# A sliding-window block's scores laid over the block before it, and the decode rows' residual and gates moved, in one layer of a hybrid decoder

## The edit

The attention's scores become 128 wide: ScalarE copies the scores of the block before to `s`, and VectorE lays the own block's scores over them where k <= q, with a predicated copy. The scale goes into the exponential. One transpose per head is left, and VectorE multiplies its result by two triangles of zeros and ones to get the two blocks for the values; ScalarE no longer evicts half of them. The decode rows' residual is added by a matmul with the identity and evicted by ScalarE instead of VectorE; the last tile's rank matmuls come ahead of the last slot sums; the decode gates are made ahead of the first expert. Semaphores of the overflow loop are shared with those of the experts (not shown).

```diff
-    c[:, C_BAND:C_BAND + P] = np.where(q > r, 0.0, -BIG)
-    c[:, C_BAND + P:C_BAND + 2 * P] = np.where(q <= r, 0.0, -BIG)
+    c[:, C_LOW:C_LOW + P] = q <= r
+    c[:, C_HIGH:C_HIGH + P] = r > q
...
-        s = sb("s", [P, NH, 2 * P])
+        flat_s = sb("s", [P, NH * 2 * P])[:, :]
+        s = flat_s[:, 0:NH * P].rearrange("p (h k) -> p h k", h=NH)
...
+        PAIRS_OUT = ((0, 3), (2, 5), (1, 4), (3, 6))
...
+        def act_before(act, tile):
+
+            for i, (h2, b) in enumerate(PAIRS_OUT):
+                act.wait_ge(scored, 4 * tile + (i + 5))
+                act.activation(s[:, 2 * h2:2 * h2 + 2, :], bank[b][:, :].rearrange("p (a w k) -> p a w k", a=2, w=2)[:, :, 0, :], ACT.Copy).then_inc(before, 1)
...
                 now(act, "smax", tile)
                 for hh in range(NH):
-                    act.activation(s[:, hh, :], s[:, hh, :], ACT.Exp, bias=top[:, 1, hh:hh + 1], accum_out=top[:, 2, hh:hh + 1])
+                    act.activation(s[:, hh, :], s[:, hh, :], ACT.Exp, scale=SCALE, bias=top[:, 1, hh:hh + 1], accum_out=top[:, 2, hh:hh + 1])
...
-                now(act, "ptm", tile)
-                last(act, "pv", tile)
-                act.activation(pT[:, 0, 0].rearrange("p a b -> p (a b)"), bank[4][:, :], ACT.Copy)
-                act.activation(pT[:, 0, 1].rearrange("p a b -> p (a b)"), bank[2][:, :], ACT.Copy).then_inc(S["pta"], 1)
...
                 act_z(act, tile + 1, n_next)
                 if n_next == P:
+                    act_before(act, tile + 1)
                     act_conv(act, tile + 1)
...
+            def act_rows_decode():
+                now(act, "woa wob", 8)
+                for c in range(4):
+                    ins = act.activation(st_raw[:, 256 * c:256 * c + 256], bank[0][32 * c:32 * c + DEC, 0:256], ACT.Copy)
+                    if c % 2 == 1:
+                        ins.then_inc(S[("hra", "hres")[c // 2]], 1)
...
             act_router(act, 7, P)
+            act_rows_decode()
             act_square(act, 8)
...
         def dve_residual(dve, i, c):
-            n, h = width(ORDER[i]), back(i)[0:width(ORDER[i]), 512 * c:512 * c + 512]
+            h = back(i)[:, 512 * c:512 * c + 512]
             now(dve, ("woa", "wob")[c], i)
-            if c == 0 and n == P:
+            if c == 0:
                 dve.wait_ge(back_in[ORDER[i] % 2], back_landed(ORDER[i]))
-            if c == 0 and n == DEC:
-                dve.wait_ge(late_in, 48)
-            if n == P:
-                ins = dve.tensor_tensor(h, h, bank[out_bank(i, c)][:, :], ALU.add)
-            else:
-                for q in range(2):
-                    piece = h[:, 256 * q:256 * q + 256]
-                    ins = dve.tensor_tensor(piece, piece, bank[0][64 * c + 32 * q:64 * c + 32 * q + n, 0:256], ALU.add)
+            ins = dve.tensor_tensor(h, h, bank[out_bank(i, c)][:, :], ALU.add)
             ins.then_inc(S[("hra", "hres")[c]], 1)
...
-                for i, (h2, b) in enumerate(((0, 3), (2, 5), (1, 4), (3, 6))):
-                    dve.wait_ge(scored, 4 * tile + (i + 5))
-                    ins = dve.scalar_tensor_tensor(
-                        out=s[:, 2 * h2:2 * h2 + 2, :], in0=bank[b][:, :].rearrange("p (a b) -> p a b", a=2), scalar=SCALE,
-                        in1=mask[:, :, :].rearrange("p a b -> p (a b)").unsqueeze(1).to_broadcast([P, 2, 2 * P]),
-                        op0=ALU.mult, op1=ALU.add)
+                if first:
+                    dve.memset(s[:, :, :], -BIG)
+                    dve.drain()
+                for i, (h2, b) in enumerate(PAIRS_OUT):
+                    if first:
+                        dve.wait_ge(scored, 4 * tile + (i + 5))
+                    else:
+                        dve.wait_ge(before, 4 * tile + (i - 3))
+                        dve.sem_inc(E_["free"], 1)
+                    ins = dve.copy_predicated(s[:, 2 * h2:2 * h2 + 2, :], con[:, C_LOW:C_LOW + P].bitcast(U32).unsqueeze(1).to_broadcast([P, 2, P]),
+                                              bank[b][:, :].rearrange("p (a w k) -> p a w k", a=2, w=2)[:, :, 1, :])
                 ins.then_inc(S["se"], 1)
...
-                dve.tensor_tensor(top[:, 0, :], top[:, 0, :], sink[:, :], ALU.max)
+                dve.scalar_tensor_tensor(out=top[:, 0, :], in0=top[:, 0, :], scalar=SCALE, in1=sink[:, :], op0=ALU.mult, op1=ALU.max)
...
                 now(dve, "ptm", tile)
                 last(dve, "pv", tile)
-                dve.tensor_copy(pT[:, 1, 0].rearrange("p a b -> p (a b)"), bank[3][:, :])
-                dve.tensor_copy(pT[:, 1, 1].rearrange("p a b -> p (a b)"), bank[7][:, :]).then_inc(S["ptb"], 1)
+                for kv in range(NKV):
+                    for blk, half in enumerate((con[:, C_HIGH:C_HIGH + P], tri)):
+                        ins = dve.tensor_tensor(pT[:, kv, blk], bank[(4, 7)[kv]][:, :].rearrange("p (r q) -> p r q", r=REP),
+                                                half.unsqueeze(1).to_broadcast([P, REP, P]), ALU.mult)
+                ins.then_inc(S["ptb"], 1)
                 dve_front_dt(dve, tile + 1, n_next)
 
                 now(dve, "ydm ecd xd z", tile)
...
-            dve_residual(dve, 8, 0)
-            dve_residual(dve, 8, 1)
             dve.wait_ge(T["slots"], 1)
             dve.tensor_scalar(slot_tab[:, 0:NE], bank[1][:, 0:NE], con[:, C_SLOT:C_SLOT + 1], None, ALU.add).then_inc(T["slots"], 1)
             dve.tensor_copy(gate_tab[:, 0:NE], bank[1][:, NE:2 * NE]).then_inc(T["slots"], 1)

...
-            def dve_late_gates():
-
-                dve_gates(dve, 8, DEC, slot_of(8))
-                dve.drain()
-                dve.tensor_tensor(late_chosen, flat_onehot[:, EARLY:PAIRS, :], flat_gate[:, EARLY:PAIRS].unsqueeze(2).to_broadcast([P, 2, NE]), ALU.mult)
-                dve_select(slice(EARLY, PAIRS), row_sel[2])
-                dve.wait_ge(T["slots"], 4)
-                dve.tensor_tensor(gate_tab[:, 0:NE], gate_tab[:, 0:NE], bank[5][:, 8 * NE:9 * NE], ALU.add).then_inc(T["slots"], 1)
+            dve_gates(dve, 8, DEC, slot_of(8))
+            dve.drain()
+            dve.tensor_tensor(late_chosen, flat_onehot[:, EARLY:PAIRS, :], flat_gate[:, EARLY:PAIRS].unsqueeze(2).to_broadcast([P, 2, NE]), ALU.mult)
+            dve_select(slice(EARLY, PAIRS), row_sel[2])
...
             dve_turned(0, 0)
-            dve_late_gates()
+            dve.wait_ge(T["slots"], 4)
+            dve.tensor_tensor(gate_tab[:, 0:NE], gate_tab[:, 0:NE], bank[5][:, 8 * NE:9 * NE], ALU.add).then_inc(T["slots"], 1)
             dve.wait_ge(dec_in, 16)
...
             for c in range(4):
-                ins = pe.matmul(bank[0][32 * c:32 * c + DEC, 0:256], mix[:, k, 0:DEC], w_out[:, k, 256 * c:256 * c + 256], start=k == 0, stop=k == KC - 1)
-                if k == KC - 1 and c % 2 == 1:
+                pe.matmul(bank[0][32 * c:32 * c + DEC, 0:256], mix[:, k, 0:DEC], w_out[:, k, 256 * c:256 * c + 256], start=k == 0, stop=False)
+
+        def pe_rows_decode(pe):
+
+            pe.wait_ge(late_in, 48)
+            for c in range(4):
+                ins = pe.matmul(bank[0][32 * c:32 * c + DEC, 0:256], ident[0:DEC, 0:DEC], st_raw[:, 256 * c:256 * c + 256], start=False, stop=True)
+                if c % 2 == 1:
                     ins.then_inc(S[("woa", "wob")[c // 2]], 1)
...
-                now(pe, "prob xtk cbm", tile)
+                now(pe, "prob", tile)
                 for kv in range(NKV):
-                    for blk in range(2):
-                        for r in range(REP):
-                            ins = pe.transpose(bank[(4, 2, 3, 7)[kv * 2 + blk]][:, r * P:(r + 1) * P], s[:, kv * REP + r, blk * P:(blk + 1) * P], ident)
+                    for r in range(REP):
+                        ins = pe.transpose(bank[(4, 7)[kv]][:, r * P:(r + 1) * P], s[:, kv * REP + r, :], ident)
                 ins.then_inc(S["ptm"], 1)
...
-                now(pe, "pta ptb vc", tile)
+                now(pe, "ptb vc", tile)
...
             pe_out(pe, 7, 1, rear)
-            for k in range(3):
+            for k in range(2):
                 pe_out_decode(pe, k)
             pe_turned(7)
-            for k in range(3, 5):
+            for k in range(2, 4):
                 pe_out_decode(pe, k)
             pe.wait_ge(T["lastT"], 1)
             pe_routed(7)
-            for k in range(5, KC):
+            for k in range(4, KC):
                 pe_out_decode(pe, k)
+            pe_rows_decode(pe)
             pe.wait_ge(T["part"], 1)
-            pe_choices(range(0, half), early, pairs, stop=False)
+            pe_choices(range(0, half - 2), early, pairs, stop=False)
+            pe_ranked(7)
+            pe_choices(range(half - 2, half), early, pairs, start=False, stop=False)
             pe.wait_ge(T["part"], 2)
             pe_choices(range(half, EARLY - 4), early, pairs, start=False, stop=False)
             pe.wait_ge(T["part"], 3)
             pe_choices(range(EARLY - 4, EARLY - 2), early, pairs, start=False, stop=False)
-            pe_ranked(7)
```

(71 more changed lines are left out.)

## The program it belongs to

```python
def swa_banded(q, k, v, sinks):          # prompt: blocks of 128 tokens
    kb, vb = with_prev(k), with_prev(v)  # each block sees itself and the block before
    rel = q_off - k_off                  # k_off = arange(256) - 128
    band = (rel >= 0) & (rel < 128)
    o = sink_attend(qb, kb, vb, band & in_seq, sinks)
...
def sink_attend(q, k, v, mask, sinks):
    s = where(mask, einsum(q, k) * 64 ** -0.5, -inf)
    m = maximum(max(s), sink)
    p = exp(s - m)
    return (p / (sum(p) + exp(sink - m))) @ v
...
def trunk_layer(x, ...):
    proj = rms_norm(x) @ w_in            # 1024 -> q | k | v | z | xBC | dt
    h = x + concatenate([attn, ssm]) @ w_out
    return h + hier_moe(rms_norm(h))     # top group of 4, then top 2 of its 8 experts
```

## The kernel as it stood

| | before |
|---|---|
| median of 3 runs | 754.74 us (754.73 to 756.13) |
| time of the profiled execution | 755.83 us |
| its span | 754.0 us |
| TensorE busy (share of the span) | 724.4 us (96%) |
| VectorE busy | 494.9 us (66%) |
| ScalarE busy | 272.3 us (36%) |
| GpSimd busy | 250.8 us (33%) |
| exponentials of the scores, L744 | 64 of 494 ns, 128x256 each |

### One profiled run, no edit

The page is one execution under the profiler, slowest core; times in us unless marked ns, Lnnn a source line. Parts: engine busy times, 40 slices in busy tenths (PEclk is TensorE's granted clock), DMA queues, the critical chain, the costliest instruction groups (busy, mean ns, idle before and its releaser), DMA issues. The chain is left out here.

```text
span 754.0 us, 13069 instructions
## 1 busy us (share of the span) xinstructions
PE 724.4 (96%) x4348; PEld 531.1 (70%) x4348; DVE 494.9 (66%) x1217; ACT 272.3 (36%) x655; POOL 250.8 (33%) x301
## 2 busy tenths in 40 slices
PE   4999999999999999999999999999699999999995
PEld 2958778685877868586546555555588888888884
DVE  2588979798896979889684557645545444444443
ACT  1345354544545454554443233221222222222221
POOL 1244133334413343431220013300345444444432
PEclk9999999999999999999999999999599999999998
DMA  9910301103030191103248778651269999999942
GB/s 307 380 50 1 115 1 59 56 1 114 0 113 0 58 262 53 59 0 96 82 148 283 241 282 289 235 223 57 86 208 337 330 333 324 340 335 332 344 94 41
DMA packets 58860, 125.66 MB, mean 167 GB/s; under 512 B 16188, under 2 KB 28508, under 8 KB 58668
## 3 DMA queue, kind: packets, MB, share of 16 engines
q1 hardware_dynamic: 47284, 99.94, 38.8%
q0 software_dynamic: 9216, 16.81, 9.7%
q10 hardware_dynamic: 2320, 8.42, 2.8%
HBM read 109.88 MB, written 33.12 MB: 190 GB/s over the span
## 5 line engine op out<-in xcount | busy, mean ns | idle before, releaser
L2133 PEld LDWEIGHTS bank<-w_arena 128*128 128x128 f32 x992 | 117.5, 195 | 15.6 <-issue 14.3
L2133 PE MATMUL bank<-w_arena 128*128 128x128 f32 x992 | 117.8, 278 | 0.9 <-ACT w_arena L870 0.9
L1798 PE MATMUL bank<-w_out_sb,mix_back 128*128 128x512 f32 x256 | 114.4, 596 | 0.0
L1798 PEld LDWEIGHTS bank<-w_out_sb,mix_back 128*128 128x128 f32 x256 | 47.0, 190 | 51.0 <-issue 50.9
L1740 PE MATMUL bank<-w_arena,tT 128*128 128x512 f32 (+1 forms) x192 | 73.5, 537 | 1.4 <-DVE tT L1067 1.4
L1740 PE MATMUL bank<-w_arena,xT 128*128 128x512 f32 (+1 forms) x192 | 71.6, 526 | 0.0
L1083 DVE SCALAR_TENSOR_TENSOR cv<-raw,par,cv 128x128 f32<-128x128 f32 x192 | 69.0, 420 | 2.4
L1485 DVE TENSOR_TENSOR w_arena<-w_arena,bank 128x128 f32<-128x128 f32 x32 | 9.2, 288 | 87.9 <-ACT w_arena L875 87.9
L1550 POOL TENSOR_TENSOR stat<-stat,eps 128x1 f32<-128x1 f32 (+4 forms) x35 | 9.6, 273 | 165.5 <-ACT junk L672 92.6
L2139 PE MATMUL bank<-w_arena 128*128 128x512 f32 x124 | 60.6, 611 | 0.7 <-DVE w_arena L1485 0.7
L1740 PEld LDWEIGHTS bank<-w_arena,tT 128*128 128x128 f32 x192 | 36.4, 194 | 33.0 <-issue 31.2
(11 more groups left out here) (325 smaller groups left out, 1206.2 us busy)
## 6 DMA issues: line engine op xcount, KB each, us to landing
w_arena<-in_w_gate SPq DMA_DIRECT2D x31, 512.0 KB, 5.3
w_arena<-in_w_up SPq DMA_DIRECT2D x31, 512.0 KB, 6.2
w_arena<-in_w_down SPq DMA_DIRECT2D x31, 512.0 KB, 9.7
x<-in_x_prompt SPq DMA_DIRECT2D x16, 512.0 KB, 5.3
w_arena<-in_w_in SPq DMA_DIRECT2D x3, 2048.0 KB, 14.6
mix_back<-in_x_prompt_by_channel SPq DMA_DIRECT2D x8, 512.0 KB, 4.0
cum_rows<-cum_dram SPq DMA_DIRECT2D x8, 512.0 KB, 4.4
mix_dram<-mix SPq DMA_DIRECT2D x8, 512.0 KB, 5.1
```

The source lines that it names most:

```text
L1798: ins = pe.matmul(bank[out_bank(i, c)][:, :], mix_back[tile % 2][:, k, :], w_out[:, k, 512 * c:512 * c + 512], start=k == 0, stop=k == KC - 1)
L2133: ins = pe.matmul(out[:, a * P:(a + 1) * P], gu[:, a, k, :], xgT[w % 2][:, k, :], start=k == 0, stop=k == KC - 1)
```

## Measured

Change in run time: -1.3%.

The changed kernel takes 745.83 us (median of 4 runs, 744.70 to 746.22) against 755.18 us for the kernel before on the same chip (4 runs); the ratio is 0.987, with a 95% interval of 0.9856 to 0.9885. The profiled execution took 745.69 us, its span is 743.8 us, 10.2 us under that of before.

What follows compares the result with a forecast made beforehand. TensorE, busy in 96% of the span, was taken to bound the kernel. Sum: 754.7 - 7.6 - 0.9 + 1.0 - 0.5 = 746.7 us; predicted 746.6 us, 744.0 to 749.5 us with eight chances in ten.

Steps and rivals of the forecast that it cites:

- TensorE bounds the tiles: Prompt tile stage: TensorE, busy in 96% of the span, hardly waits there, so taking instructions off it shortens the time.
- half the transposes are worth 7.6 us: Prompt tiles: eight of sixteen transposes per tile go; all 128 took 15.3 us, so half gives 7.6 us.
- The wait for VectorE ahead of the decay products: Prompt tiles: TensorE's wait before the products with the decay matrix should go, gaining 0.9 us.
- ScalarE's four new copies per tile: Prompt tiles: the extra score copies fall into idle time of ScalarE, which is busy in 36% of the span.
- The masked eviction of the probabilities: Prompt tiles: four VectorE products need at most 2.7 us, with room for 2.8 us before the values product; just fits.
- The allowance: Prompt tiles: 1 us of loss allowed for tiles in which the new eviction of the probabilities does not fit.
- The change to the experts is a draw: After the tiles: decode residual leaving VectorE, 1.72 us, and an earlier first gather balance decode gates before TensorE's first turn.
- the gate matmuls that leave the first expert: First expert: the decode gate matmuls no longer run there, counted as a gain of 0.53 us.
- the wait of before, 3.08 us: Change to the experts: TensorE waited 3.08 us at its first turn, ahead of which the decode gates now come.

## Review

### Why the prediction was right, and what it mis-sized

The main cause is in the prompt tiles. TensorE sets the pace there, and laying the own block's scores over those of the block before takes eight of sixteen transposes per tile off it. The shortest tile went from 43.75 to 42.88 us, 0.87 us for eight transposes or 7.0 us for 64. With eight useless transposes per tile put back into the changed kernel every tile took 43.75 us again, and the kernel 751.70 us instead of 745.83, so that 3.0 of the 9.3 us gained over the kernel before were left. With the new attention alone the kernel gained 7.1 us. Step by step:

- **TensorE bounds the tiles, and half the transposes are worth 7.6 us.** Right; the size is 7.0 us. The forecast halved the busy time of all transposes, 15.3 us, and busy time counts the end of each run of them, which overlaps the next product. The starts of the instructions that follow are the better measure.
- **The wait for VectorE ahead of the decay products goes: 0.9 us.** Right, and under-sized: it is 1.5 us. Read off the distances between tiles, TensorE lost 2.0 us before and 0.5 us after, all of it between a tile's transposes and its values product. With the transposes put back it lost nothing, and the stage was still 2.0 us shorter than before; so this part comes from VectorE and ScalarE having less to do on scores 128 wide instead of 256. VectorE's reduction, for one, fell from 2.28 to 1.22 us a tile. That ScalarE's four new copies per tile cost TensorE nothing was taken without a sum, and held: the 28 copies took 9.2 us in all, and the list of TensorE's waits has none for them.
- **The masked eviction of the probabilities might not fit in 2.8 us, 1.0 us allowed for it.** It fits, but only just, as the prediction had it: the four products took 2.48 us and ended 0.06 to 0.24 us before the values product started, 0.06 to 0.07 us in five of the eight tiles, and no tile shows a wait at that product. The allowance was not needed, though VectorE has no slack left there. A copy of 128x512 out of the accumulators (PSUM) took 0.68 us, and a product with a triangle takes 683 ns on average, so the mask came free. The Trainium skill ("VectorE: DVE Perf Modes", "Why PSUM operands drop a tier") says that any operand in PSUM holds a float32 operation of VectorE to the plain rate, one times; that a copy and a product took the same time here agrees. The Trainium skill ("TensorE: Matmul & The Clock Gate", "Part 4: PE-mode transpose") says that a transpose's result lands in PSUM and must be copied out; here 512 columns were evicted four times per tile before and after, so halving the transposes saved TensorE's time only.
- **The change to the experts is a draw, and 0.5 us come from the gate matmuls that leave the first expert.** The draw was to come of the decode residual leaving VectorE, against the decode gates standing ahead of TensorE's first turn of gathered rows. This is the step that failed, though the sum hardly shows it. The stretch from the last prompt tile's normalisation to that turn became 1.4 us shorter (18.32 to 16.91 us), the sum of larger effects that partly cancel. Making the decode gates early cost 2.7 us there: with the gates back in the first expert the turn started when the gather landed, after 14.19 us. The first expert gave 1.3 us of that back in the trace, and the kernel took 743.09 us, against 745.83 for the changed one. So without the early gates the stretch is 4.1 us shorter than before, by the residual and by the new place of the last tile's rank together. With the residual back on VectorE in the changed kernel the turn came 2.1 us later and the kernel took 747.29 us: not the residual's 1.72 us alone, but the square, the root and the normalisation of the decode rows that stood behind it. The slot table of the first gather stood behind it too: the gather was issued 13.4 us after the last prompt tile's normalisation before, 12.65 us with the residual back, and 9.9 us in the changed kernel. The new place of the rank was not tried by itself; the first two of these times give it about 0.7 us, an estimate. Inside the first expert 0.4 us came back, near the 0.5 us forecast.
- **The sum.** Forecast 7.6 + 0.9 - 1.0 + 0.5 = 8.0 us. By the traces 7.0 + 1.5 in the tiles, 1.4 + 0.4 at the experts and 0.1 between, less 0.2 at the start: 10.2 us of span, 9.35 us between the medians. In the tiles the first two terms were off by 0.6 us each in opposite directions, so that their sum, 8.5 us, is right by luck. The allowance and the draw were too cautious, by 1.0 and 1.4 us. The prediction still lies only 0.8 us over the measured 745.83 us, because the medians differ by 0.9 us less than the spans and the kernel before took 755.18 us in these runs, not the 754.7 us that the sum started from.

The forecast did not see that the gather, once it no longer waits for the residual, lands at 528.7 us (issued at 524.36 us, 4.3 us on the way), while the gates are ready only at 530.4 us. It set the gates against the wait of before, 3.08 us, as if that wait stayed; but the same change shortened it, to 1.54 us in the kernel with the gates back in the first expert.

### What to carry to other kernels

Where one engine is busy all the time, price a change by what leaves that engine, measured between starts of its instructions in stages that repeat; the list of waits and the sum of busy time were each off by 0.6 us over the eight tiles here. When a change both frees a path and moves other work into the gap that the path left, price the move against the gap as it will be: here a step that looked free cost 1.4 us by the trace and 2.7 us by the medians, and leaving it out gave the fastest kernel of the study. A mask can be free where data must be evicted anyway: here the masked product took as long as the copy. But VectorE now has 0.06 us of slack between the transposes and the values product, so a further cut of TensorE's work between them may gain nothing; that was not tried.

### What was not expected of the hardware

In one execution a single late load cost about three times its wait. In the profiled execution of the kernel with the decode gates back in the first expert, TensorE waited 1.62 us for a load of the prompt (timeline):

```profile
403.03 6.74 PE L1798 MATMUL bank<-w_out_sb,mix_back 128*128 128x512 f32 x8 [1.62 <-DMA x<-in_x_prompt]
409.69 1.91 PE L1969 MATMUL bank<-xT,q_blk 128*8 128x128 f32 x16
411.54 3.70 PE L1798 MATMUL bank<-w_out_sb,mix_back 128*128 128x512 f32 x8
```

The eight matmul records behind the wait took 6.74 us, the next eight of that line 3.70 us, and the same eight in the changed kernel 3.69 us. By stretch of time, the granted clock (PEclk, share of full speed) of that execution:

```profile
398.00:401.50 3.50, 3.41 (x26) 2.61 (x24) 2.33 (x11) 1.40 (x4) 0.32 (x2) 1.00 1.08 361
401.50:409.00 7.50, 5.97 (x7) 2.53 (x8) 1.71 (x4) 1.08 (x2) 0.42 (x1) 0.56 0.75 251
409.00:412.00 3.00, 3.00 (x19) 1.66 (x18) 0.35 (x1) 0.00 (x0) 0.00 (x0) 0.97 0.38 113
```

The third column from the right is the clock: 1.00 ahead of the wait, 0.56 over the stretch of the wait and most of the eight records, 0.97 after it. So TensorE, busy up to a wait of 1.6 us, ran most of the next 6.7 us at the lower of its two levels, 1.2 GHz, and the wait cost about 1.62 + 3.05 = 4.7 us. The stretch from the last values product to the last prompt tile's normalisation, in which it lies, took 149.8 us against 145.0 in the changed kernel. In the kernel with the residual back on VectorE TensorE waited 0.35 us for such a load; the clock stayed at 1.00, and the next eight records took 3.70 us. The other five runs of the kernel with the wait took 741.0 to 743.8 us; none of them was profiled.
